# A hybrid attention and state-space block: the last stage as two stages, one for the state space of all spans and one for the gates of all spans

## The edit

phase3 is replaced by two stages. s5_stage does the state space of all four spans in one written order (s5_order) that every engine follows: the outputs of span r are interleaved with the sums of span r + 1. The weight of u stays resident, hidden states have two buffers, tables four; all PSUM evictions except the scaling are ScalarE's; the result goes to a new DRAM tensor ybT_d. gate_stage then does the gates of all 8 halves, again in one order: all gate weights resident, one ring of eight PSUM banks, hidden states, ya and yb in two buffers, the gates za, glu, zb of the next half ahead of the output projection of this one, and the final norm for four tiles at once. The state-space tables in SBUF are given back before the gate stage.

```diff
-        front(K)
-        phase2(K)
-        phase3(K)
+        with ExitStack() as es5:
+            K.T5, K.BA5, K.BA5p, K.CA5 = [es5.enter_context(nc.sbuf_tensor(name, [128, 32, 128], BF16)) for name in ("T5", "BA5", "BA5p", "CA5")]
+            front(K)
+            phase2(K)
+            s5_stage(K)
+        gate_stage(K)
...
+def s5_order():
+    def sums(r):
+        steps = []
+        for who in "BA":
+            steps += [("u", r, who, j) for j in range(8)]
+            if who == "A":
+                steps += [("p8", r, "B", 6), ("p8", r, "B", 7)]
+            steps += [("ut", r, who, g8) for g8 in range(4)]
+            for sl in range(8):
+                steps.append(("sum", r, who, sl))
+                if sl >= 2:
+                    steps.append(("p8", r, who, sl - 2))
+        return steps + [("p8", r, "A", 6), ("p8", r, "A", 7)]
+
+    def outputs(r):
+        return ([("carry", r, "", 0)] + [("z", r, "z", sl) for sl in range(8)] + [("xp", r, "", g8) for g8 in range(4)]
+                + [("y", r, "", sl) for sl in range(8)] + [("ge", r, "", 0)] + [("yt", r, "", fc) for fc in range(4)])
+
+    order = sums(0)
+    for r in range(NR):
+        a, b = outputs(r), sums(r + 1) if r + 1 < NR else []
+        order += a[:1] + b[:4]
+        for step, other in zip(a[1:9], b[4:12] or [None] * 8):
+            order += [step, other] if other else [step]
+        n = 9
+        for i, step in enumerate(b[12:]):
+            while n < len(a) and (n - 9) * len(b[12:]) <= i * len(a[9:]):
+                order.append(a[n])
+                n += 1
+            order.append(step)
+        order += a[n:]
+    return order
...
+def s5_take(K, B, which, step):
+    t, ring, banks = K.nc.tensor, B.ring[which], B.PF if which == "f" else B.PB
+    k, n = len(ring), len(banks)
+    if k >= n:
+        old = ring[k - n]
+        steps = B.dve if old[0] in ("sum", "z") else B.act
+        t.wait_ge(steps.sem, steps.at[("read",) + old])
...
+def s5_scale_vector(K, B, step, n):
+    t1, t2 = B.tmp[2 * (n % 2)], B.tmp[2 * (n % 2) + 1]
+    tb = B.tabs[n % 4]
+    v.wait_ge(B.tab_in[n % 4], 32 * (n // 4 + 1))
+    v.wait_ge(pe.sem, pe.at[step])
+    dve.settle()
+    s5_free_wait(K, B, v, step)
+    s5_times(B, v, t1[:], t2[:], B.bank[step][:], s5_cos(tb[:, 0:256]), tb[:, 256:768], ("read",) + step)
+    dve.settle()
+    dve.done(v.tensor_tensor(out=s5_scaled(B, step), in0=t1[:], in1=t2[:], op=ALU.add), ("S",) + step)
...
+def s5_x3(K, B, r, m):
+    v.wait_ge(B.pool.sem, B.pool.at["x2", r, m])
+    dve.done(v.scalar_tensor_tensor(out=x2[:], in0=x2[:], scalar=1.0 / 0.044715, in1=xs[:], op0=ALU.add, op1=ALU.mult), ("x3", r, m))
...
+def s5_scalar(K, B):
+        elif kind == "yt":
+            if i == 0 and r:
+                a.wait_ge(B.yb_out, 16 * r)
+            a.wait_ge(pe.sem, pe.at[step])
+            act.done(a.activation(out=B.ybT[:, i, :].rearrange("p (n j) -> p n j", j=8), in_=B.bank[step][:].rearrange("p (j n) -> p n j", j=8), func=AF.Copy), ("read",) + step, step)
...
+def gate_order():
+    def gates(h):
+        tiles = [("za", h, fc) for fc in range(4)]
+        for fc in range(4):
+            tiles += [("glu", h, fc), ("zb", h, fc)]
+        return tiles
+
+    order = gates(0)
+    for h in range(2 * NR):
+        for fc in range(9):
+            if fc < 8:
+                order += [("ga", h, fc), ("gb", h, fc)]
+            if fc:
+                order += [("ua", h, fc - 1), ("ub", h, fc - 1)]
+        if h + 1 < 2 * NR:
+            order += gates(h + 1)
+        order += [("o", h, e) for e in range(8)]
+    return order
...
+def gate_sync(K, B):
+    s.dma_start(out=B.wza[:], in_=K.wb_in[:, :, C_ZA:C_ZA + 512]).then_inc(B.za_in, 16)
+    gate_load_hT(K, B, 0)
+    s.dma_start(out=B.bgl[:], in_=K.bglu_col).then_inc(B.small_in, 16)
+    gate_load_y(K, B, 0)
+    s.dma_start(out=B.wgl[:], in_=K.wb_glu).then_inc(B.gl_in, 16)
+    s.dma_start(out=B.wzb[:], in_=K.wb_in[:, :, C_ZB:C_ZB + 512]).then_inc(B.zb_in, 16)
+    s.dma_start(out=B.wga[:], in_=K.wb_in[:, :, C_GA:C_GA + 1024]).then_inc(B.ga_in, 16)
+    s.dma_start(out=B.wgb[:], in_=K.wb_in[:, :, C_GB:C_GB + 1024]).then_inc(B.ga_in, 16)
+    s.dma_start(out=B.wua[:], in_=K.wb_upa).then_inc(B.up_in, 16)
+    s.dma_start(out=B.wub[:], in_=K.wb_upb).then_inc(B.up_in, 16)
+    gate_load_hT(K, B, 1)
+    gate_load_y(K, B, 1)
+    s.dma_start(out=B.wo[:], in_=K.wb_out).then_inc(B.o_in, 16)
+    s.dma_start(out=B.gfin[:], in_=K.gfin_rep).then_inc(B.small_in, 16)
...
+def gate_scalar(K, B):
+    a.wait_ge(dve.sem, dve.at["ready"])
...
+def gate_vector(K, B):
+    v.wait_ge(B.small_in, 32)
+    dve.done(v.tensor_scalar(out=B.bgl[:], in0=B.bgl[:], scalar1=0.5, scalar2=None, op0=ALU.mult))
+    v.wait_ge(B.up_in, 32)
+    dve.done(v.tensor_scalar(out=B.wua[:], in0=B.wua[:], scalar1=4.0, scalar2=None, op0=ALU.mult), "ready")
```

More of the change, by code:

```diff
@@ L1363, in phase3 @@
[L1363 to L1371, removed]
@@ new lines, in s5_stage @@
+        B.tabs = [sb(f"v_tab{i}", [128, 768], BF16) for i in range(4)]
+        B.Ut = [sb(f"v_Ut{i}", [128, 32, 128], BF16) for i in range(2)]
+        B.UT = [sb(f"v_UT{i}", [128, 32, 128], BF16) for i in range(3)]
+        B.SA = sb("v_SA", [128, 4096], BF16)
+        B.SP = sb("v_SP", [128, 4096], BF16)
+        B.Xp = sb("v_Xp", [128, 4096], BF16)
+        B.yg = B.Xp
+        B.XpT = sb("v_XpT", [128, 32, 128], BF16)
+        B.ybT = sb("v_ybT", [128, 4, 1024], BF16)
+        B.tmp = [sb(f"v_t{i}", [128, 512], F32) for i in range(4)]
@@ new lines, in s5_stage @@
+        B.gel = [sb(f"v_g{i}", [128, 512], F32) for i in range(6)]
+        B.tri5 = sb("v_tri5", [128, 2, 128], BF16)
+        B.Xin8 = sb("v_Xin8", [8, 512], F32)
+        B.rows = [sb(f"v_row{i}", [8, 512], F32) for i in range(3)]
+        B.xrow = sb("v_xrow", [40, 512], BF16)
+        B.e128 = sb("v_e128", [8, 2, 512], F32)
+        B.ecol = sb("v_ecol", [128, 320], BF16)
+        B.erws = sb("v_erws", [40, 1024], BF16)
+        B.PB = [ps(f"v_pb{i}", [128, 1024], BF16) for i in range(2)]
@@ new lines, in s5_stage @@
+        B.PF = [ps(f"v_pf{i}", [128, 512], F32) for i in range(5)]
+        B.P8 = ps("v_p8", [128, 512], F32)
+        B.ring = {"f": [], "b": []}
+        B.bank = {}
+        B.const_in = sem("v_const_in")
+        B.wu_in = sem("v_wu_in")
+        B.h_in = [sem(f"v_h_in{i}") for i in range(2)]
+        B.tab_in = [sem(f"v_tab_in{i}") for i in range(4)]
+        B.yb_out = sem("v_yb_out")
+        B.pe = Steps(K, nc.tensor, sem("v_pe"), "v_pe")
+        B.act = Steps(K, nc.scalar, sem("v_act"), "v_act")
@@ new lines, in s5_stage, with s5_load_hT @@
+        B.dve = Steps(K, nc.vector, sem("v_dve"), "v_dve")
+        B.pool = Steps(K, nc.gpsimd, sem("v_pool"), "v_pool")
+        s5_sync(K, B)
+        s5_tensor(K, B)
+        s5_scalar(K, B)
+        s5_vector(K, B)
+        s5_pool(K, B)
+        stage_end(K)
+def s5_load_hT(K, B, k):
+    if k < NB:
+        if k >= 2:
+            K.nc.sync.wait_ge(B.pe.sem, B.pe.at["block", k - 2])
+        K.nc.sync.dma_start(out=B.hT[k % 2][:], in_=K.hT_d[k + 1 if k % 2 == 0 else k - 1]).then_inc(B.h_in[k % 2], 16)
@@ new lines, in s5_free_wait, with s5_carry_vector @@
+def s5_free_wait(K, B, e, step):
+    kind, r, who, i = step
+    if r and i == 0:
+        e.wait_ge(B.pe.sem, B.pe.at[("yt", r - 1, "", 3) if kind == "z" else ("z", r - 1, "z", 7)])
+def s5_carry_vector(K, B, r):
+    v, pe, dve = K.nc.vector, B.pe, B.dve
+    r1, r2, r3 = B.rows
+    t1, t2 = B.gel[0], B.gel[1]
+    cosb, sinb = B.e128[:, 0, :].rearrange("p (g r q) -> p g r q", g=4, r=2), B.e128[:, 1, :]
+    v.wait_ge(pe.sem, pe.at["p8", r, "A", 7])
+    dve.settle()
+    if r:
+        v.wait_ge(pe.sem, pe.at["z", r - 1, "z", 7])
+    dve.done(v.tensor_copy(out=B.xrow[0:8, :], in_=B.Xin8[:]))
+    dve.done(v.tensor_tensor(out=r1[:], in0=B.Xin8[:], in1=B.P8[0:8, :], op=ALU.add))
+    dve.done(v.tensor_copy(out=r2[:], in_=B.P8[32:40, :]), ("carry", r))
+    dve.settle()
+    s5_times(B, v, t1[0:8, :], t2[0:8, :], r1[:], cosb, sinb, None)
+    dve.settle()
+    dve.done(v.tensor_tensor(out=r3[:], in0=t1[0:8, :], in1=t2[0:8, :], op=ALU.add))
+    dve.settle()
+    dve.done(v.tensor_copy(out=B.xrow[32:40, :], in_=r3[:]), ("xown", r))
+    dve.done(v.tensor_tensor(out=r2[:], in0=r2[:], in1=r3[:], op=ALU.add))
+    dve.settle()
+    s5_times(B, v, t1[0:8, :], t2[0:8, :], r2[:], cosb, sinb, None)
+    dve.settle()
+    dve.done(v.tensor_tensor(out=B.Xin8[:], in0=t1[0:8, :], in1=t2[0:8, :], op=ALU.add))
@@ new lines, in s5_x3, with s5_yg @@
+def s5_x3(K, B, r, m):
+    v, dve = K.nc.vector, B.dve
+    xs, x2 = B.gel[2 * (m % 3)], B.gel[2 * (m % 3) + 1]
+    v.wait_ge(B.pool.sem, B.pool.at["x2", r, m])
+    dve.done(v.scalar_tensor_tensor(out=x2[:], in0=x2[:], scalar=1.0 / 0.044715, in1=xs[:], op0=ALU.add, op1=ALU.mult), ("x3", r, m))
+def s5_yg(K, B, r, m):
+    v, dve = K.nc.vector, B.dve
+    xs, x2 = B.gel[2 * (m % 3)], B.gel[2 * (m % 3) + 1]
```

(190 more changed lines are left out.)

780 lines of the change are left out of this document (217 added, 563 removed).

## What the kernel has to compute

```python
h = rmsnorm(x, g_norm) * (1 + scale) + shift
q, k, v, f_logit, z_a, u, z_b, g_a, g_b = split(h @ w_in)
y_a = forgetting_attention(q, k, v, log_sigmoid(f_logit + b_f)) * silu(z_a)
y_b = gelu(s5_ssm(u, ...))             # 32 groups of 16 channels, 64 complex states each
y_b = y_b * sigmoid(y_b @ w_glu + b_glu)
y_b = y_b * silu(z_b)
merged = sigmoid(g_a) * (y_a @ w_up_a) + sigmoid(g_b) * (y_b @ w_up_b)
x = x + gate * (merged @ w_out)
return rmsnorm(x, g_final)
```

## Baseline

| | us |
|---|---|
| median of 3 runs | 3194.84 (3185.58 to 3197.62) |
| the profiled execution | 3202.71 |
| its span on the slowest core (5) | 3201.1 |
| busy in the span: TensorE, ScalarE, VectorE, GpSimd | 2292.2, 1689.9, 1158.2, 493.0 |
| mean granted TensorE clock, all cores | 0.845 to 0.850 |

### Its profile

One profiled execution on the slowest core, in us unless ns is written; L12 is line 12 of the kernel. 1 busy time (PEld: TensorE's weight loads), 2 busy tenths in 40 slices (PEclk: granted clock), 3 DMA queues, 4 the chain that ended last, 5 costly groups with the idle time before them and its releaser, 6 DMA issues.

```text
span 3201.1 us, 54301 instructions; the slowest of 8 cores (3159.8 to 3201.1 us)
## 1 busy us (share of the span) xinstructions
PE 2292.2 (72%) x20114; PEld 1302.8 (41%) x20114; DVE 1158.2 (36%) x1877; ACT 1689.9 (53%) x2158; POOL 493.0 (15%) x418
## 2 busy tenths in 40 slices
PE   5333339889989998999888553984578655874587
PEld 1132325555655565556454331432233323332233
DVE  5555762111211131112000037433564357425734
ACT  0475612889899979997999512321142104220322
POOL 4588740000000000000000001220021002110112
PEclk8655559999999999999999875997689867986699
DMA  6557535991312231111000222253215322542243
GB/s 182 165 177 170 180 101 190 100 140 59 98 55 68 67 104 45 47 57 58 5 5 5 91 66 78 86 158 130 80 54 165 115 68 80 165 136 66 74 143 114
DMA packets 208825, 315.79 MB, mean 99 GB/s; under 512 B 31362, under 2 KB 181698, under 8 KB 203194
## 3 DMA queue, kind: packets, MB, share of 16 engines
q1 hardware_dynamic: 169450, 260.36, 26.2%
q0 software_dynamic: 17872, 18.40, 4.9%
q10 hardware_dynamic: 21248, 33.56, 2.9%
HBM read 282.32 MB, written 56.20 MB: 106 GB/s over the span
## 4 chain that ended last, share of the span: by engine, by line
PE 46%; ACT 16%; DVE 14%; DMA 9%; issue 8%; POOL 5%; SPq 1%; DVEq 0%; ACTq 0%; POOLq 0%
ACT p_pT L1166 12%; PE p_s L1136 12%; PE p_pf L1576 7%; PE p_b L1062 4%; PE p_o L1098 4%; PE p_pf L1510 4%; DMA p_hT<-hT_d 3%; PE p_b L1060 3%; DMA p_tab<-tab_s 3%; PE p_pf L1605 2%; PE p_pf L1620 2%; PE p_pf L1616 2%; DVE p_SY L1837 1%; DVE p_t L1745 1%; PE p_pf L1591 1%
## 5 line engine op out<-in xcount | busy, mean ns | idle before, releaser
L1166 ACT ACTIVATE p_pT<-p_s,p_biasq 128x1024 bf16<-128x1024 f32 (+7 forms) x1280 | 1137.2, 986 | 115.5 <-PE p_s L1136 41.7
L1098 PEld LDWEIGHTS p_o<-V,p_pT 128*128 128x128 bf16 x8448 | 410.7, 98 | 232.3 <-issue 19.7
L1098 PE MATMUL p_o<-V,p_pT 128*128 128x65 bf16 x8448 | 466.8, 194 | 10.4 <-issue 9.9
L1136 PE MATMUL p_s<-QA,KA 128*128 128x512 bf16 (+3 forms) x1152 | 338.5, 360 | 53.8 <-ACT p_pT L1166 47.5
L1136 PE MATMUL p_s<-QB,KB 128*128 128x512 bf16 (+3 forms) x1152 | 341.6, 363 | 46.8 <-ACT p_pT L1166 41.3
L1905 POOL TENSOR_TENSOR p_t<-p_t 128x512 f32<-128x512 f32 x32 | 36.6, 1147 | 1923.9 <-ACT p_t L1680 1923.9
L1576 PE MATMUL p_pf<-p_hT,p_w 128*128 128x512 bf16 x1024 | 230.2, 379 | 0.0
L380 PE MATMUL f_ptr<-id_b,f_hn 128*128 128x128 bf16 x512 | 62.2, 308 | 196.9 <-DVE f_hn L579 127.6
L1510 PE MATMUL p_pf<-p_w,p_hT 128*128 128x512 bf16 x512 | 132.1, 426 | 99.2 <-DMA p_hT<-hT_d 99.2
L1719 ACT ACTIVATE p_th<-p_pf 128x512 bf16<-128x512 f32 x128 | 76.3, 598 | 227.6 <-PE p_pf L1576 222.6
L1062 PE MATMUL p_b<-p_hT,p_wk 128*128 128x512 bf16 x512 | 164.1, 386 | 15.8 <-DVE QB L1190 15.6
(11 more groups left out here) (371 smaller groups left out, 3476.8 us busy)
## 6 DMA issues: line engine op xcount, KB each, us to landing
p_hT<-hT_d SPq DMA_DIRECT2D x40, 2048.0 KB, 9.9
p_w<-wb_in SPq DMA_DIRECT2D x52, 1024.0 KB, 9.5
f_x<-x SPq DMA_DIRECT2D x16, 2048.0 KB, 12.5
hT_d<-f_hT ACTq DMA_DIRECT2D x16, 1024.0 KB, 6.6
p_w<-wb_out SPq DMA_DIRECT2D x16, 1024.0 KB, 7.0
p_x<-x SPq DMA_DIRECT2D x32, 512.0 KB, 5.9
out<-p_x ACTq DMA_DIRECT2D x32, 512.0 KB, 4.8
f_early<-w_ada SPq DMA_DIRECT2D x12, 1024.0 KB, 7.4
```

Source lines behind the costliest of these rows:

```text
L1098: ins = t.matmul(B.o[:, c0:c0 + 65], lhsT=p_t[:, qt * 128:(qt + 1) * 128], rhs=v_t[:, kt % 16, hl, :], start=False, stop=(last and qt % 4 ...
L1136: ins = t.matmul(s_t[:, c0:c1], lhsT=k_t[:, kt % 16 * 128:(kt % 16 + 1) * 128], rhs=q_t[:, c0:c1], start=True, stop=(not here))
L1166: act.done(a.activation(out=B.pT[g % 4][:, col:1024], in_=B.s[g % 2][:, col:1024], func=AF.Exp, bias=B.biasq[:, P2_BIAS[sq] + kt, h:h + 1] ...
```

## Forecast, written ahead of the run

VectorE was to bound the state space, 520 us, and TensorE the gates, 636 us with start, end and border: 1156 us against 1389, 233 less, taken as 215, so 2980 us, range 2935 to 3055.

## Measured

Change in run time: -9.8%.

| | before | after |
|---|---|---|
| median of 4 runs, us | 3196.23 (3185.58 to 3207.16) | 2882.28 (2881.2 to 3048.34) |
| ratio | | 0.9016, 95% interval 0.8978 to 0.9055 |
| profiled execution's time, us | 3202.71 | 2881.2 |
| its span, slowest core | 3201.1 (core 5) | 2878.7 (core 1) |
| mean granted clock | 0.845 to 0.850 | 0.888 to 0.892 |

The kernel is 314 us faster; 2980 was forecast, with 2935 as the lower bound.

A forecast was written before the change was run, and what follows sets the result against it.

The forecast's parts named there:

- The state space is a chain that no engine fills, and VectorE becomes its bound.: State space: interleaving hides one span's TensorE products behind VectorE's work on the other; VectorE bounds, 112 us a span.
- A scaled slice costs VectorE 2.84 us.: State space: one scaled slice takes VectorE 2.84 us; the 24 of a span take 68 us.
- The activation costs 20 us a span.: State space: the activation takes 8 x (0.69 + 4 x 0.44) = 20 us a span.
- Carry 8 us, hand-overs 16 us a span.: State space: some 8 us a span for the carry, 16 us for hand-overs that the in-order streams keep.
- the last outputs: End of the state space: the last span's outputs, with nothing to overlap, take 83 us.
- loads and first sums: Start of the state space, with nothing to overlap: 15 us of loads and 86 us for the first sums.
- The state space was forecast at 520 us: Whole state space: 15 us of loads, 86 for first sums, 3 x 112, and 83 for last outputs, 520 us.
- A span waits 22.6 us for its hidden states, which find no second buffer; that goes.: Last stage before the change: each span waits 22.6 us for hidden states lacking a second buffer; the change removes this.
- The gates run at the full clock, 581 us.: Gate stage: bound by TensorE, 145 us a span at full clock, four times, 581 us.
- Start, end and border of the gates, 55 us.: Gate stage: some 35 us loading resident weights, 15 for the last normalisation and store, 5 for the border.
- Small waits are never all gone: Whole kernel: the summed gain of 233 us is taken as 215, as small waits remain.
- The feared other side: Last stage: interleaved queues block each other at low clock, 158 us a state-space span, kernel about 3260 us; slower 0.03.

## Afterwards

### Why the prediction was right in direction and too cautious in size

**The main cause of the measured outcome.** The kernel got 314 us faster because the state-space part of a span, 175 us before, takes 88.5 us from carry to carry. Counted from the attention stage's last store (core 1 here, the slowest core in the other runs), the whole state space fell from 715 to 415 us; the gates, with their end, only from 666 to 648. Three runs divide this. With the two stages apart, but the spans one after the other and with one hidden-state buffer and two table buffers as before, the kernel took 3027.9 us, 168 less than before, and its state space 574 us: 141 less. With a second hidden-state buffer and four table buffers it took 2988.3 us, and the state space 529: 45 less. With two spans interleaved, 2882.3 us and 415: 114 less. So the largest piece of the state space's gain is neither the interleaving nor the added buffers, but what the separation and its rewritten streams took out. The pieces hold in this order only: four table buffers alone took some 60 us off the kernel before, and two instead of four cost the changed kernel 8.

**What that piece is.** An inner span of both kernels, cut at the same instructions, shows it. The kernel before is on core 1, the second is the one with the stages apart, no interleaving and the old numbers of buffers, on core 0:

| part of one span, us | before | stages apart |
|---|---|---|
| TensorE's wait between the last gate product and the first product of u | 19.2 | 0 |
| partner's block: first product of u to first scaled slice | 21.3 | 24.7 |
| first scaled slice to first product of u of the own block | 25.5 | 14.8 |
| own block: first product of u to first scaled slice | 21.8 | 24.7 |
| first scaled slice to the carry | 22.3 | 19.6 |
| carry to the first group of the activation | 39.3 | 32.3 |
| the activation, to the first transpose of its result | 18.8 | 15.6 |
| transposes and evictions, to the next product | 7.6 | 4.0 |
| sum | 175.8 | 135.7 |

About 20 of the 40 us come from the place of the hidden states' loads in the queue. Before, the next span's load stood behind the last loads of x and the stores that free their buffers (19.2 us), and the own block's stood behind tables of the partner's block: it was asked for at 2223.2 and landed at 2231.2 us, while in the separated kernel the own block's products begin 4 us before the partner's last slice is scaled. That is 7 us more; 6 come back, as the tables now stand behind the single buffer's load. Some 13 us come from the scaled slices, 24 of them at 2.3 instead of 2.84 us, as a table is given back one instruction earlier. The activation gives 3 us, with one VectorE instruction fewer a slice, and the eviction of the transposed result, 4.7 us a tile before and 1.0 after, 4 us. The other two later spans are 38 to 39 us shorter, the first, which has no border, 24. The causes are read off the two traces; none of them was run by itself.

**Point by point.**
- "The state space is a chain that no engine fills, and VectorE becomes its bound." Right. VectorE is busy 206 of 265.5 us between the first and the last carry, 78%, against 59% with the spans one after the other.
- "A scaled slice costs VectorE 2.84 us." **This is the step that failed.** That spacing held waits for tables, which last up to 2.7 us on that core. The four instructions of a slice take 0.69 + 0.41 + 0.41 + 0.69 us, and slices follow every 2.26 us in the changed kernel. With four table buffers put into the kernel before and nothing else, they follow every 2.06 us, and the kernel took 3126 and 3131 us beside 3184 and 3194: the loads had set the pace. At 24 slices a span the term was 14 us too large, over the 96 slices 56 us. A wait that the change removes was priced as work that stays.
- "The activation costs 20 us a span." It took VectorE 8.0 + 5.4 = 13.4 us. The 0.44 us of a piece was a mean over overlapping records and over meetings with GpSimd; a group of four pieces that meets no GpSimd product takes 0.90 us, not 1.76, and mid-span all but one of the eight do.
- "Carry 8 us, hand-overs 16 us a span." 88.5 - 24 x 2.26 - 13.4 = 20.9 us for both together, against 24. So a span was forecast at 112 us and took 88.5, three of them 70 us less; the last outputs took 57 us (from the last carry to 2231) instead of 83, loads and first sums 92 (from the attention stage's last store at 1815.8 to 1908.0) instead of 101. The 83 us stood without a working; the kernel before itself needs 66 us from the carry to the first gate product. The state space was forecast at 520 us and took 415: this term alone is wider than the whole miss of 98 us.
- "A span waits 22.6 us for its hidden states, which find no second buffer; that goes." It went, but the second buffer was not what it needed: in the separated kernel with one buffer TensorE does not wait at a border either. The load had stood behind loads of x and stores.
- "The gates run at the full clock, 581 us." Right within 9 us: from the first to the last product it was 590 us without the stall at the start. From 2290 us on TensorE was busy 572 of 580 us at clock 0.99, and 32 products take 6.90 us there (2413.01 to 2419.91), 0.216 us each. (Four times the 145 us of the forecast is 580.) The Trainium skill, page "TensorE: Matmul & The Clock Gate", section "Wait — 56ns, not 53.3ns?", gives 215.7 ns from start to start for 512 columns at the full clock; the trace agrees.
- "Start, end and border of the gates, 55 us." It was 57.5: 45 at the start and 12.5 at the end, from the last product on. ScalarE reads no gate tile until VectorE has scaled wua, and VectorE waits first for the last load in the queue, the final norm's weights: 67 us. TensorE fills its eight banks and stands 32 us. The rest of the start is 13 us of loads.
- "Small waits are never all gone", 18 us taken off the gain: not needed, as the sum of the terms was too cautious already.
- The feared other side, queues that block one another at the low clock, did not come: the clock rose, from about 0.63 in a span's state space to 0.82 to 0.88.
- Table buffers matter less in the changed kernel: two instead of four cost it 8 us (2890.1 against 2882.3, with overlapping intervals), and some 60 us in the kernel before. The other span's work need not be the reason, as without interleaving and with two buffers the z slices still follow every 2.30 us.

**The gates.** Their products ran 62 us closer, but the resident weights cost a start of 45 us (13 + 32) that the kernel before did not have. In the gate stage of after, VectorE's wait for the last load in the queue, TensorE's for a bank, and TensorE's for the merged tile:

```profile
DVE g_bgl L1878 <- DMA g_gfin<-gfin_rep: 67.3, 1, 67.3
PE g_pf L1836 <- DVE g_t L1891: 32.2, 1, 32.2
PE g_pf L1840 <- POOL g_merged L1938: 2.5, 1, 2.5
```

With the old place of the output projection alone it took 2905.0 us, with that and five banks 2929.5, so 23 and another 24 us, a division uncertain by some 10 us. In the first the wait for the merged tile is 19.8 us, in the second thirteen waits for a bank make 18.6. The other 15 of the 62 us are not assigned.

### What to carry to other kernels

Before the spacing of an instruction is taken as the engine's pace, add up its own instructions: 2.84 us of spacing over 2.2 us of work was a wait for loads, and a change that feeds the engine better removes it. Look also at when a buffer is given back: with two table buffers in both, slices follow every 2.84 us where it is given back after the fourth instruction and every 2.30 us where it is given back after the third (read off two traces, not run by itself). When stages alternate on one queue of loads, look for a load that stands behind another stage's store. And after a split, check which load the first reader really waits for: here a norm's weights, needed last, held ScalarE for the whole start.

### What the runs showed of the hardware that was not expected

**VectorE and GpSimd hold each other up.** The same four pieces of the activation take 0.9 or 1.74 us, by whether they meet a GpSimd product. At the end of the state space (after, core 1: start us, us, instruction), each group meets a GpSimd product:

```profile
2205.49 1.74 DVE L1611 SCALAR_TENSOR_TENSOR v_Xp<-v_g 128x128 bf16<-128x128 f32 x4 [0.22 <-ACT v_g L1484]
2206.01 1.07 POOL L1647 TENSOR_TENSOR v_g<-v_g 128x512 f32<-128x512 f32 x1 [1.90 <-ACT v_g L1517]
2207.18 0.69 DVE L1601 SCALAR_TENSOR_TENSOR v_g<-v_g 128x512 f32<-128x512 f32 x1
2207.79 1.73 DVE L1611 SCALAR_TENSOR_TENSOR v_Xp<-v_g 128x128 bf16<-128x128 f32 x4
2208.06 1.11 POOL L1647 TENSOR_TENSOR v_g<-v_g 128x512 f32<-128x512 f32 x1 [0.98 <-ACT v_g L1517]
```

Mid-span most do not meet:

```profile
2046.04 0.90 DVE L1611 SCALAR_TENSOR_TENSOR v_Xp<-v_g 128x128 bf16<-128x128 f32 x4 [0.23 <-ACT v_g L1484]
...
2047.54 1.04 POOL L1647 TENSOR_TENSOR v_g<-v_g 128x512 f32<-128x512 f32 x1 [6.46 <-ACT v_g L1517]
2048.69 0.69 DVE L1601 SCALAR_TENSOR_TENSOR v_g<-v_g 128x512 f32<-128x512 f32 x1 [1.75 <-POOL v_g L1647]
2049.30 0.89 DVE L1611 SCALAR_TENSOR_TENSOR v_Xp<-v_g 128x128 bf16<-128x128 f32 x4
```

One piece of a group, 0.28 us otherwise, stretches to as much as 1.13 us, so the group is about 0.84 us longer while GpSimd's product lasts 1.07. The one group of that span that meets a product, at 2064.03 us, takes 1.73 us, and the product 1.41 instead of 1.04. The Trainium skill, page "SBUF — State Buffer", section "SBUF: two separate sides", says that VectorE instructions with two SBUF inputs and GpSimd instructions that read SBUF take a shared pair of ports in turn, each for a whole instruction. The trace fits that; no run here moved the product elsewhere to show it.

**The order of a strided copy.** The same 128x1024 bfloat16 eviction from PSUM took ScalarE 4.7 us when it wrote SBUF with a stride of eight elements and read PSUM in order, and 1.02 us when it wrote in order and read PSUM with the stride. The Trainium skill, page "SBUF — State Buffer", section "Door 1: The DMA port swizzle", says that an SBUF access that crosses to another line of 16 bytes pays a penalty; every element of the slow write does. The trace fits that, and shows no such price for the strided read of PSUM; the change of layout was not run by itself.
